# The sample rows run through the tail of a decoder layer ahead of the prompt rows

**Trace summary.** The page is one execution under the profiler, slowest core; times in us unless marked ns, Lnnn a source line. Parts: engine busy times, 40 slices in busy tenths (PEclk is TensorE's granted clock), DMA queues, the critical chain, the costliest instruction groups (busy, mean ns, idle before and its releaser), DMA issues.

```text
span 1208.7 us, 13408 instructions
## 1 busy us (share of the span) xinstructions
PE 1056.9 (87%) x4644; PEld 594.7 (49%) x4644; DVE 667.0 (55%) x1704; ACT 447.5 (37%) x1269; POOL 388.7 (32%) x382
## 2 busy tenths in 40 slices
PE   6999999899999997999999898887778778877776
PEld 5778876665697675544454454322223222222111
DVE  2362236456411338666576667676767666666454
ACT  3232220334122223444443445345434443444343
POOL 0510004550000002534453355463444344444330
PEclk9999999999999998999999999999999999999989
DMA  8421232743996779999999999999999999999994
GB/s 329 141 105 36 70 108 77 295 150 120 358 397 261 320 235 362 426 428 426 427 426 426 426 427 426 427 427 426 427 426 427 426 427 427 426 427 426 426 427 185
DMA packets 62069, 403.75 MB, mean 334 GB/s; under 512 B 8561, under 2 KB 11569, under 8 KB 15409
## 3 DMA queue, kind: packets, MB, share of 16 engines
q0 software_dynamic: 43520, 306.24, 60.4%
q1 hardware_dynamic: 16176, 94.56, 20.6%
q10 hardware_dynamic: 2304, 2.10, 0.5%
HBM read 396.92 MB, written 5.42 MB: 333 GB/s over the span
## 4 chain that ended last, share of the span: by engine, by line
PE 56%; DMA 29%; ACT 9%; DVE 3%; issue 1%; POOL 1%; SPq 0%; ACTq 0%; POOLq 0%; DVEq 0%
PE ps L1236 21%; DMA near<-peer_uv,idx 14%; PE ps L691 14%; DMA far<-peer_uv,idx 11%; PE ps L699 7%; DMA W<-ca_wv 2%; ACT dg L1580 2%; PE ps L820 2%; ACT L1560 1%; PE ps L1219 1%; ACT L1571 1%; DVE near L2161 1%; DMA W<-w_out 1%; ACT wv L1575 1%; DMA W<-ca_wq 1%
## 5 line engine op out<-in xcount | busy, mean ns | idle before, releaser
L1236 PE MATMUL ps<-near,dg 128*128 128x512 f32 (+1 forms) x896 | 439.1, 617 | 79.7 <-ACT dg L1580 79.6
L2251 POOL DMA_INDIRECT near<-peer_uv,idx x224 | 251.1, 1121 | 409.7 <-PE ps L1236 300.3
L2161 DVE CUSTOM_DVE_ANT_0 near<-near,XN 128x1024 f32<-128x1024 f32 x206 | 252.0, 1223 | 136.8 <-DMA near<-peer_uv,idx 136.4
L1236 PEld LDWEIGHTS ps<-near,dg 128*128 128x128 f32 (+1 forms) x896 | 157.0, 187 | 294.8 <-ACT dg L1580 158.5
L691 PE MATMUL ps<-xT,W 128*128 128x288 f32 (+2 forms) x896 | 188.5, 349 | 4.7 <-DMA W<-ca_wq 1.7
L691 PEld LDWEIGHTS ps<-xT,W 128*128 128x128 f32 x896 | 145.9, 192 | 76.6 <-issue 57.7
L1571 ACT ACTIVATE gl<-act 128x1 f32<-128x1 f32 x288 | 58.0, 202 | 322.5 <-DVE act L2161 322.2
L1236 PE MATMUL ps<-far,dg 128*128 128x512 f32 (+1 forms) x256 | 125.4, 623 | 31.0 <-ACT dg L1580 31.0
L1580 ACT ACTIVATE dg<-const,wv 128x128 f32<-128x128 f32 (+1 forms) x288 | 113.1, 393 | 9.4
L1236 PEld LDWEIGHTS ps<-far,dg 128*128 128x128 f32 (+1 forms) x256 | 41.1, 176 | 114.3 <-ACT dg L1580 72.7
L2251 POOL DMA_INDIRECT far<-peer_uv,idx x64 | 67.5, 1054 | 83.3 <-PE ps L1236 76.3
(11 more groups left out here) (404 smaller groups left out, 1107.9 us busy)
## 6 DMA issues: line engine op xcount, KB each, us to landing
W<-w_in SPq DMA_DIRECT2D x11, 1024.0 KB, 4.8
W<-peer_wq SPq DMA_DIRECT2D x11, 1024.0 KB, 8.8
W<-w_out SPq DMA_DIRECT2D x8, 1024.0 KB, 7.1
MR<-mk_s SPq DMA_DIRECT2D x8, 1024.0 KB, 9.6
W<-ca_wq SPq DMA_DIRECT2D x8, 1024.0 KB, 8.0
MR<-mv_s SPq DMA_DIRECT2D x8, 1024.0 KB, 10.6
W<-ca_wo SPq DMA_DIRECT2D x8, 1024.0 KB, 7.3
W<-ca_wk SPq DMA_DIRECT2D x4, 1024.0 KB, 5.0
```

What stands on the lines that cost most here:

```text
L1236: ins = mm(PS[0:m, 2 + 2 * t + half, :], dg[:, n % DGS, 0:m], row(n)[:, D + half * 512:D + (half + 1) * 512], start=False, stop=False, ski ...
L2161: V.tensor_tensor_reduce(out=u, in0=u, in1=x, scale=1.0, scalar=0.0, op0=ALU.mult, op1=ALU.add, accum_out=M["act"][:, par, k:k + 1]).then_ ...
L2251: G.indirect_dma_start(row(n), None, io["peer_uv"], bass.IndirectOffsetOnAxis(ap=M["idx3"][:, it % 3, k:k + 1], axis=0))\
```

**Old kernel.**

| | before |
|---|---|
| median of 3 runs | 1213.23 us |
| span of the profiled execution | 1208.7 us |
| TensorE busy | 1056.9 us (87%) |
| VectorE busy | 667.0 us (55%) |
| ScalarE busy | 447.5 us (37%) |
| GpSimd busy | 388.7 us (32%) |
| bytes moved by DMA | 403.75 MB, mean 334 GB/s |
| software queue (the gathers) | 306.24 MB |
| gathers of `peer_uv` | 288 of 1 MB |

**Reference program.**

```python
xp = xp + merge_groups(ya, yb, yc, yd, out_g[l], w_out[l])
xp = xp + cross_attend(rmsnorm(xp, norm_g[l, 1]), ca_wq[l], ca_wo[l], mk, mv)
xp = xp + peer_ffn(rmsnorm(xp, norm_g[l, 2]), peer_wq[l], peer_keys[l], peer_u[l], peer_v[l])
...
xs = xs + merge_groups(ya, yb, yc, yd, out_g[l], w_out[l])
xs = xs + cross_attend(rmsnorm(xs, norm_g[l, 1]), ca_wq[l], ca_wo[l], cache_mem_k[l], cache_mem_v[l])
xs = xs + peer_ffn(rmsnorm(xs, norm_g[l, 2]), peer_wq[l], peer_keys[l], peer_u[l], peer_v[l])
...
def block(xt):                                     # peer_ffn
    q = (xt @ wq).reshape(PEER_BLOCK, PEER_HEADS, 2, PEER_DK // 2)
    s = jnp.einsum('phcd,hcnd->phcn', q, keys)
    top_s, top_i = lax.top_k(s, PEER_TOPK)
    ...                                            # 16 x 16 candidate pairs
    best_s, best_j = lax.top_k(cand_s, PEER_TOPK)
    e_idx = jnp.take_along_axis(cand_i, best_j, axis=-1)
    gate = jax.nn.softmax(best_s, axis=-1)
    act = jax.nn.gelu(jnp.einsum('pd,phkd->phk', xt, u_tab[e_idx]), approximate=False)
    return jnp.einsum('phk,phkd->pd', gate * act, v_tab[e_idx])
```

**Change tried.** The blocks of weights are read for the samples alone ("S") and for the prompt alone ("P"). Samples go through `w_out`, `ca_wq`, cross-attention, `ca_wo` and all eight blocks of `peer_wq` first, with the prompt's attention, `w_out` and the first block of its `ca_wq` in between. The samples' eight head blocks are taken in one row, and the prompt's last three blocks of `ca_wq` (45 to 47) stand after them; the samples' first choice of experts (`topk` 0) lies under the first two. The samples' 32 slots come first of the 288, and their dot products (`dot`) and sums (`sum`, four slots to a step) are laid out by hand between the prompt's cross-attention, `ca_wo`, norms and first three head blocks. All eight blocks of `peer_wq` are read twice, so 60 blocks of weights are read where there were 55. A sample product is laid on the four 32-row quarters of TensorE, and `groupsum` adds the quarters. The ring of gathers has 7 places throughout. The page pools `k_pool` and `v_pool` are gathered as one.

```diff
 BLOCKS = (
     blocks("w_in", "F", "all", range(6))
     + [("w_in", 1536, 260, "T", "all"), ("w_in", 1796, 256, "F", "all"), ("w_in", 2052, 256, "T", "all"),
        ("w_in", 2308, 256, "F", "all"), ("w_in", 2564, 256, "F", "all"), ("w_in", 2820, 256, "T", "all")]
     + blocks("ca_wk", "F", "mem", range(4)) + blocks("ca_wv", "T", "mem", range(4))
-    + blocks("w_out", "T", "A", range(4)) + blocks("w_out", "T", "B", range(4))
-    + blocks("ca_wq", "F", "A", range(4)) + blocks("ca_wq", "F", "B", range(4))
-    + blocks("ca_wo", "T", "A", range(4)) + blocks("ca_wo", "T", "B", range(2))
-    + blocks("peer_wq", "F", "A", range(1)) + blocks("ca_wo", "T", "B", range(2, 4))
-    + blocks("peer_wq", "F", "A", range(1, 3)) + blocks("peer_wq", "F", "all", range(3, 8))
-    + blocks("peer_wq", "F", "B", range(3))
+    + blocks("w_out", "T", "S", range(4)) + blocks("ca_wq", "T", "S", range(4))
+    + blocks("w_out", "T", "P", range(4)) + blocks("ca_wo", "T", "S", range(4))
+    + blocks("ca_wq", "F", "P", (0,)) + blocks("peer_wq", "T", "S", range(8)) + blocks("ca_wq", "F", "P", (1, 2, 3))
+    + blocks("ca_wo", "T", "P", range(4)) + blocks("peer_wq", "F", "P", range(8))
 )
-OUT_A, OUT_B, Q_A, Q_B, O_A, O_B, O_C, H_B = 20, 24, 28, 32, 36, 40, 43, 52
-HEAD_A = (42, 45, 46, 47, 48, 49, 50, 51)
+OUT_S, Q_S, OUT_P, O_S, Q_P, O_P, H_P = 20, 24, 28, 32, 36, 48, 52
+HEAD_S = tuple(range(37, 45))
+SUMMED = tuple(range(Q_S, Q_S + 4)) + HEAD_S
 RING = 3
 GAP = 3
 NIT = 18
@@ -69,10 +63,11 @@
 TBV, TLF, TCV, TDV, TW = 0, 256, 260, 516, 772
 
 
-COLS_OF = {"all": (0, N), "A": (P, N), "B": (0, P), "mem": (0, MEM)}
-TILES_OF = {"all": (0, 1, 2), "A": (1, 2), "B": (0,), "mem": (0, 1)}
...
-WIDE = 8 * TOPK
+NEAR = 7
 
...
-         ("rw_last", 0), ("rw_sample", None), ("rw_out", 1), ("rw_last", 1), ("fill", 11), ("gsum", 0), ("attn", None),
-         ("sgu_gate", None), ("gscale", (0, GA)),
-         ("gscale", (0, GB)), ("sattn_soft", None), ("sgu_norm", None), ("sattn", None), ("sgu", 0), ("gsum", 1),
-         ("gscale", (1, GA)), ("sgu", 1), ("gsum", 3), ("sgu", 2), ("fill", 19), ("ahead", (OUT_A, 4)), ("gsum", 2),
-         ("gscale", (3, GA)), ("ahead", (OUT_A, 6)), ("gscale", (2, GA))]
-        + [("lin", OUT_A), ("gscale", (1, GB)), ("lin", OUT_A + 1), ("gscale", (3, GB)), ("lin", OUT_A + 2), ("gscale", (2, GB))]
-        + [("lin", OUT_A + 3), ("stat", (0, 1)), ("lin", OUT_B), ("part", 0), ("lin", OUT_B + 1)]
-        + [("stat", (0, 2)), ("lin", OUT_B + 2), ("lin", OUT_B + 3), ("norm", (0, (1, 2))), ("stat", (0, 0))]
-        + [("lin", Q_A + i) for i in range(4)] + [("norm", (0, (0,)))] + [("lin", Q_B + i) for i in range(4)]
-        + [("scross_k", None), ("cross", None), ("scross_v", None)] + [("lin", O_A + i) for i in range(4)]
-        + [("stat", (1, 1)), ("lin", O_B), ("part", 1), ("ahead", (O_B + 1, 3)), ("stat", (1, 2)), ("norm", (1, (1,))),
-           ("lin", O_B + 1), ("norm", (1, (2,)))]
-        + [("lin", HEAD_A[0]), ("score", (0, "A")), ("lin", O_C), ("lin", O_C + 1), ("first", 0), ("stat", (1, 0))]
-        + [("lin", HEAD_A[1]), ("score", (1, "A")), ("lin", HEAD_A[2]), ("score", (2, "A"))]
-        + [("residual", 1), ("norm", (1, (0,))), ("first", 1)]
-        + [("rounds", it) for it in range(NIT)] + [("finish", 2)])
...
+         ("rw_last", 0), ("rw_sample", None), ("rw_out", 1), ("rw_last", 1), ("fill", 11),
...
+         ("sgu_gate", None), ("attn", 0), ("attn", 1), ("sgu_norm", None), ("attn", 2), ("s_qb", None), ("attn", 3),
+         ("sgu", 2), ("attn", 4), ("sgu", 0), ("attn", 5), ("sgu", 1), ("attn", 6),
+         ("s_sc", 1), ("attn", 7), ("s_sc", 0), ("s_mx", 1), ("attn", 8), ("s_mx", 0), ("s_nm", 1), ("s_pt", 1),
+         ("attn", 9), ("s_nm", 0), ("s_pt", 0), ("s_o", 1), ("attn", 10), ("s_o", 0), ("s_ot", 1), ("attn", 11),
+         ("s_ot", 0), ("attn", 12), ("s_gsum", None), ("fill", 19), ("attn", 13), ("s_gscale", None)]
+        + [("lin", OUT_S + i) for i in range(4)]
+        + [("attn", 14), ("part", 0), ("attn", 15), ("stat", (0, 2)), ("attn", 16), ("norm", (0, 2)), ("attn", 17),
+           ("lin", Q_S), ("attn", 18), ("ssum", Q_S), ("lin", Q_S + 1), ("gsum", 0), ("ssum", Q_S + 1), ("lin", Q_S + 2),
+           ("gsum", 1), ("gscale", 0), ("ssum", Q_S + 2), ("lin", Q_S + 3), ("gsum", 2), ("gscale", 1),
+           ("ssum", Q_S + 3), ("s_qx", None), ("gsum", 3), ("gscale", 2), ("gscale", 3), ("s_ck", 0), ("s_ck", 1)]
+        + [("lin", OUT_P), ("s_cmx", None), ("s_cnm", None), ("lin", OUT_P + 1), ("s_cpt", None), ("lin", OUT_P + 2),
+           ("s_cv", 0), ("lin", OUT_P + 3), ("s_cv", 1), ("stat", (0, 1)), ("s_oxt", 0), ("s_oxt", 1), ("stat", (0, 0)),
+           ("s_oxt", 2), ("s_oxt", 3), ("norm", (0, 1))]
+        + [("lin", O_S + i) for i in range(4)] + [("norm", (0, 0)), ("part", 1), ("lin", Q_P), ("stat", (1, 2)), ("norm", (1, 2))]
+        + [("lin", 37), ("lin", 38), ("ssum", 37), ("lin", 39), ("ssum", 38), ("lin", 40), ("ssum", 39), ("lin", 41), ("ssum", 40),
+           ("lin", 42), ("ssum", 41), ("lin", 43), ("ssum", 42), ("lin", 44), ("ssum", 43), ("lin", 45), ("ssum", 44),
+           ("s_score", None), ("topk", (0, 8)), ("lin", 46), ("topk", (0, 7)), ("gate", 0), ("shares", 0), ("lin", 47)]
+        + [("cross", 0), ("topk", (1, 3)), ("cross", 1), ("topk", (1, 3)), ("cross", 2), ("topk", (1, 3)), ("cross", 3),
+           ("topk", (1, 3)), ("cross", 4), ("dot", 0), ("topk", (1, 3)), ("gate", 1), ("shares", 1), ("cross", 5), ("dot", 1),
+           ("cross", 6), ("dot", 2), ("cross", 7), ("dot", 3), ("weigh", 0), ("cross", 8), ("dot", 4),
+           ("cross", 9), ("dot", 5), ("cross", 10)]
+        + [("lin", O_P), ("sum", 0), ("dot", 6), ("lin", O_P + 1), ("dot", 7), ("weigh", 1), ("sum", 1),
+           ("dot", 8), ("dot", 9), ("lin", O_P + 2), ("dot", 10), ("dot", 11), ("weigh", 2), ("sum", 2), ("dot", 12),
+           ("lin", O_P + 3), ("stat", (1, 1)), ("dot", 13), ("stat", (1, 0)), ("dot", 14), ("norm", (1, 1)), ("dot", 15),
+           ("weigh", 3), ("sum", 3), ("norm", (1, 0)), ("dot", 16), ("lin", H_P), ("dot", 17), ("score", 0), ("topk", (2, 3)),
+           ("dot", 18), ("topk", (2, 3)), ("dot", 19), ("weigh", 4), ("sum", 4), ("topk", (2, 3)), ("dot", 20),
+           ("topk", (2, 3)), ("dot", 21), ("topk", (2, 3)), ("gate", 2), ("lin", H_P + 1), ("dot", 22), ("shares", 2),
+           ("score", 1), ("dot", 23), ("weigh", 5), ("sum", 5), ("topk", (3, 3)), ("dot", 24), ("topk", (3, 3)),
+           ("dot", 25), ("lin", H_P + 2), ("topk", (3, 3)), ("dot", 26), ("score", 2), ("topk", (3, 3)), ("dot", 27),
+           ("weigh", 6), ("sum", 6), ("topk", (3, 3)), ("dot", 28), ("dot", 29), ("residual", 1), ("dot", 30), ("dot", 31),
+           ("weigh", 7), ("sum", 7)]
+        + [("rounds", it) for it in range(SAMPLE_ITS, NIT)] + [("finish", 0)])
...
     def work(it):
 
-        return [HEAD_A[3 + it]] if it < 5 else [H_B, H_B + 1] if it == 5 else [H_B + 2] if it == 6 else []
+        return [H_P + it + 1] if it < 7 else []
...
+            elif t == 2 and (who == "S" or u in QUARTERED):
+
+                q, part = step % 4, step // 4
+                k = 2 * q + part
+                x = xTs[:, k, :] if who == "S" and BLOCKS[b][0] not in ADDS else a[:, k, T:N]
+                ins = mm(PS[TS * q:TS * q + TS, u % 2, 0:nn], x, block_of(b)[:, k, 0:nn], start=part == 0, stop=part == 1,
+                         skip_group_check=True)
...
+        def ssum(b):
+
+            i = SUMMED.index(b)
+            first = (2 * i if b < O_S else 2 * HEAD_S.index(b)) * TS
+            pe.wait_ge(*at("act_lin", ("unit", LAST[b])))
+            if i >= 2:
+                pe.wait_ge(*at("act_qs", SUMMED[i - 2]))
+            for j in range(2):
+                ins = mm(PS[:, 6 + i % 2, first + j * TS:first + (j + 1) * TS], quarters[:, i % 2, j * P:(j + 1) * P], cst("groupsum"),
+                         start=True, stop=True, skip_group_check=True)
+            ins.then_inc(*inc("pe_qs", b))
 
         def gap(label, n=GAP):
...
+        def sum_four(i):
+
+            for n in range(4 * i, 4 * i + 4):
+                pe.wait_ge(*at("act_dg", n))
+            for half in range(2):
+                for q in range(4):
+                    n = 4 * i + q
+                    ins = mm(PS[TS * q:TS * q + TS, 6 + half, :], sample_dg(n), row(n)[:, D + half * 512:D + (half + 1) * 512],
+                             start=i == 0, stop=4 * i + 4 == SAMPLE_SLOTS, skip_group_check=True)
+                    if half:
+                        ins.then_inc(*inc("pe_v", n))
+
...
+        def weigh(i):
+
+            for n in range(4 * i, 4 * i + 4):
+                weigh_slot(n, cst("groupsum"), sample_dg(n), n - 8)
...
-        pool.wait_ge(*at("dve_cx", "ys"))
+
+
+        pool.wait_ge(*at("pe_mr", ("v", 1)))
         for n in range(SLOTS):
             it, k = divmod(n, TOPK)
             if k == 0:
                 pool.wait_ge(*at("dve_idx", it))
             if BEFORE[n] is not None:
```

(194 more changed lines are left out.)

1077 lines of the change are left out of this document (509 added, 568 removed).

**After the run.** Change in run time: +8.1%.

The changed kernel takes 1311.97 us (median of 4 runs, 1307.71 to 1317.17) against 1212.67 us before (median of 4 runs): a ratio of 1.081, 95% interval 1.077 to 1.084. It is 99 us slower.

The account below looks back on a forecast made before the run. The prediction took the kernel as DMA bound from the first gather on: first gather 445, bytes left 738, tail 11 and unfilled DMA 20 sum to 1214 us of span, 1216 us as the median, 8 times in 10 between 1182 and 1248.

Parts of the forecast that it names:

- The side, slower: Whole kernel: slower by over 0.5% given chance 0.43, against 0.34 for faster and 0.23 for within 0.5%.
- 20 us of unfilled DMA: Stage of the samples' gathers: time charged for DMA engines not kept full, 20 us, against a refill hole of 11 us before.
- the first gather at 445 us: Ahead of the gathers: the first one would come near 445 us, 15 us earlier than the 460.3 us before.
- DMA bound from the first gather on: From the first gather to the end: DMA sets the time, moving 427 GB/s at a share of 1.01.
- bytes left divided by 427 GB/s: Behind the first gather: 288 gathers and 12 weight blocks, 315 MB against 312 before, take 738 us.
- 445 + 738 + 11 + 20 = 1214 us of span: Whole kernel: first gather, transfer of the bytes left, old tail and unfilled DMA, in that order, sum to the span.
- the loop of issue, landing, dot and sum: Samples' stage: each sum frees four places, and the next needs a new gather; 13 us a round against 9.8 us for four gathers.
- deferred 45 us of prompt work and added 30 us: Ahead of the first gather: prompt work moved behind it, against 20 us of head blocks and 10 us of sample chain added.
- Cheaper products on quarters relieve TensorE: Sample products on TensorE: laying them on quarters lightens TensorE, which is not the limit; no size given.
- Seven places instead of 8 and 13 should still hold: Ring of gathers: 7 places suffice, as a place is used again after 17 us and the loop takes about 12.
- The strongest way to the other side: Case for faster: interleaving keeps the queue full and the first gather comes at 435 us, giving 1188 us; no separate chance.

**Why the prediction was wrong.**

The prediction was 1216 us (1182 to 1248), the outcome 1312 us. The side, slower, was held the likeliest; the size is far off, and the mechanism named for the middle stage was the wrong one. Two terms failed: the 20 us of unfilled DMA while the samples' gathers run (54 us measured, and the limit was the work of their slots in the engines' order, not the landing of the gathers), and the first gather at 445 us (486 measured).

**The main cause.** The samples' 32 expert slots (a gather, a dot product, a weight and a share of a sum each) were put between the prompt's steps in a list that every engine follows in order, and there their work adds to the prompt's chain instead of hiding beside it. The stage from the first gather to the 33rd takes 151 us, where it took 82 us before. With the samples' gathers kept and only their work left out, the kernel took 1254.13 us instead of 1311.97: the work costs 58 us of the 99. With only their gathers left out it took 1308.37 us, as long as with them. So it is the work, not the fetching. With gathers and work both left out, the prompt's first gather came 73 us earlier and the kernel took 1236.75 us. Counted from the samples' first choice of experts and without their gathers, the dot products and weights alone lengthen the stage by 32 us, the sums alone by 23 us, and both together by 71 us. The rest, about 17 us, appears only when sums and dot products meet. The trace has two things there, TensorE standing at a sum for ScalarE's last diagonal and then running the sum at the lower clock; how the 17 us divide between them is not shown. The Trainium skill (PSUM — Partial Sum Buffer, Engine vs sequencer instructions) says that ScalarE, VectorE and GpSimd work strictly first in, first out, and that TensorE's matmuls start in program order; the timeline agrees: the next prompt block begins at 543.4 us, behind a sum that waited 2.7 us until its fourth diagonal was done at 540.2 us, though nothing in the block needs that sum.

**The other 41 us.** The kernel with the samples' gathers and without their work is still 41 us slower than the kernel before. Its first gather comes 28 us later (488.2 against 460.3 us), and its DMA engines move 421 instead of 427 GB/s, about 10 us over the 315 MB behind it. So hiding the samples' work entirely would, by this reading, not have made the change pay.

**"DMA bound from the first gather on."** It failed for the first 151 us. The DMA engines moved 274 GB/s there. The sum "bytes left divided by 427 GB/s" fits only from the 33rd gather on, where before and after differ by 2.7 us. The predicted sum of 445 + 738 + 11 + 20 = 1214 us of span fell 92 us short of the measured 1306: 41 us in the first gather, 34 in the unfilled DMA and about 10 in the rate. The last 7 were not traced.

**"20 us of unfilled DMA for the stage of the samples."** This term was mis-sized and wrongly founded. The 41 MB moved in the 151 us of the stage need 97 us at 427 GB/s, so 54 us went unfilled. The first part of the reasoning held: the first sum stood behind the whole cross-attention, and the eighth gather waited 36.4 us (35 us had been estimated). But the prediction then took the loop of issue, landing, dot and sum for the limit, 13 us a round. With the samples' gathers taken out of that loop nothing changed, so landing was no part of the limit. The rounds took 11 to 23 us, as in each a prompt block of 7 us or other steps of the prompt, VectorE's additions, up to four dots of 1.2 us, parts of a choice of experts, the diagonals and a sum of 1.9 to 3.6 us come largely one behind the other.

**"The first gather at 445 us."** It came at 486.0 us, 25.7 us later than before instead of 15 earlier. The prediction deferred 45 us of prompt work and added 30 us, and it put TensorE's idle time and clock at nothing. From 200 us to the first gather TensorE was busy for 228.7 us in the changed kernel and for 243.7 us in the kernel before: 15 us less, the size that the sum had. But its idle time rose from 16.6 to 57.3 us, and its mean granted clock fell from 0.99 to 0.83. Some 24 us of this idle time lie between 200 and 260 us, 16 of them in one wait behind a small load, and 26 us between the samples' first `w_out` product (320.5 us) and their first choice (476.5 us), in which their chain is narrow: their eight head blocks ran at a mean granted clock of 0.57 (441 to 464 us). With 4 MB of keys and values loaded later, that longest wait shrank from 16.1 to 10.2 us, and the first gather still came at 489.3 us. What the rest of that wait and each of the samples' steps cost was not tried, so the split of this part stays open.

**"Cheaper products on quarters relieve TensorE."** They are cheaper: with no wait ahead of it, a sum of four slots takes 1.9 us, against about 2.0 us for one slot of the prompt. All products with the diagonals fell from 564.5 to 529.2 us, though most sums ran at the lower clock, up to 3.6 us each. But TensorE's busy time stayed (1062 us against 1057), as other work grew: the samples' own products with the weights and the additions of their quarters took 43 us ahead of the first gather, which the prediction did not price.

**"Seven places instead of 8 and 13 should still hold."** It held nearly in the steady part, where DMA moves 421 GB/s instead of 427, about 9 us over the 256 gathers of the prompt. From the 33rd gather on the changed kernel had some 4 MB less to move (408 GB/s over 668.8 us against 416 over 666.1), which makes up for that. That the shorter ring is the reason for the 6 GB/s was not tried. In the stage of the samples the ring does show: the prompt's first choice of experts was ready at 601.9 us, but its first gather waited until 637.1 us behind the sum that frees its place. What a deeper ring would have saved is open.

**The strongest way to the other side** asked for a queue kept full by the interleaving, and for a first gather at 435 us. The run with the gathers and without their work shows that the queue can be kept full under the prompt's chain (414 GB/s from 490 to 574 us). The early first gather was reached by no run: the earliest, in the changed kernel, stood at 486 us.

**What to carry to other kernels.**

Work that is moved under another chain is hidden only on engines that the chain leaves free and at places where it doesn't have to be waited for. Where all engines follow one list in order, price each inserted piece on every engine that the host chain passes, and try to let a consumer (here the sum) stand at least one step behind its producer (not tried here). To learn whether a stage waits for data or for work, take out the data and keep the work: here that one run changed the time by less than 4 us, and it overturned the reading by the landings. Then do the reverse, keep the data and take out the work: that gives the price of the work at equal bytes, here 58 us, and what would be left of the loss if it were hidden, here 41 us. Splitting the rows of a dense stage in two chains also has a price: ahead of the first gather TensorE stood idle 41 us longer here, at a mean granted clock of 0.83 instead of 0.99.

**What the runs showed of the hardware.**

TensorE's clock followed its idle time. In the changed kernel, the first sum of four slots had no wait ahead of it, the fourth a wait of 5.3 us, and the third row is a prompt block that follows that sum:

```profile
528.70:530.50 1.80, 1.80 (x17) 0.38 (x16) 1.56 (x3) 0.13 (x1) 0.00 (x0) 1.00 0.37 68
573.80:577.40 3.60, 3.60 (x17) 0.68 (x17) 1.23 (x2) 0.00 (x0) 0.00 (x0) 0.50 0.11 43
579.80:586.80 7.00, 7.00 (x32) 5.89 (x32) 0.00 (x0) 0.38 (x1) 1.90 (x3) 1.00 0.96 389
```

The sums took 1.9 us at a granted clock of 1.00 (2.4 GHz) and 3.6 us at 0.50 (1.2 GHz), and the block 7.1 us at 1.00. So the stage's mean of 0.85 is a mixture: its prompt blocks ran mostly at the whole clock, its sums behind waits at the half one. With the sums alone, and no wait ahead of any, the clock stayed at 0.98:

```profile
486.00:564.00 78.00, 68.42 (x371) 52.83 (x370) 25.51 (x88) 16.21 (x43) 0.00 (x0) 0.98 0.22 81
```

The Trainium skill (TensorE: Matmul & The Clock Gate, Part 1: The HAM clock gate) calls the low clock the default state, which activity releases; by that rule the trace agrees, 26.5 us against 15.4 us for the same eight sums.

Also not expected: 32 gathers of 1 MB, running at 414 GB/s beside the weight blocks, left the prompt's steps up to its first choice of experts nearly as they were, 93.7 us against 90.1 without them. They were not free for all that: with them the kernel took 1254.13 us, without them 1236.75.
